# Two input loads issued first, and eight matmuls of a zeroed tile ahead of the first statistics

### Which function is being tuned?

```python
def rmsnorm(x, g):
    xf = x.astype(jnp.float32)
    y = xf * lax.rsqrt(jnp.mean(xf * xf, axis=-1, keepdims=True) + RMS_EPS)
    return (y * g.astype(jnp.float32)).astype(x.dtype)

def first_block(x, mem, norm_mix_g, w_in, ...):
    h = rmsnorm(x, norm_mix_g[l])
    p = h @ w_in[l]
    ...
```

### What does the change do?

The input is loaded in two pieces of 512 KB where it was four of 256 KB, and these two issues stand ahead of all others; the first constants follow, then the vector table. The squares are still four, two of them now waiting for each load. VectorE's first instruction zeroes half of a scratch tile, and TensorE's first instructions are eight float32 matmuls (128 x 128 by 128 x 256) of that tile into the bank that the statistics use.

```diff
-        s_in = {n: sem("s_in_" + n) for n in ("x0", "x1", "x2", "x3", "mem", "vec", "con", "con2", "conr", "g", "c")}
+        s_in = {n: sem("s_in_" + n) for n in ("x0", "x1", "mem", "vec", "con", "con2", "conr", "g", "c")}
...
+        s_warm = sem("s_warm")
...
             na = nb = 0
+            for i in range(2):
+                load(f"x{i}", x[:, 4 * i:4 * i + 4, :], xT[:, 4 * i:4 * i + 4, :])
+            load("con", cst[:, 0:NCON0], con[:, 0:NCON0])
             load("vec", vc[:, :], vec)
-            for i in range(4):
-                load(f"x{i}", x[:, 2 * i:2 * i + 2, :], xT[:, 2 * i:2 * i + 2, :])
-            load("con", cst[:, 0:NCON0], con[:, 0:NCON0])
...
                     if site == "mix":
-                        e.wait_ge(*landed(f"x{n}"))
+                        e.wait_ge(*landed(f"x{n // 2}"))
...
+            v.memset(tr[3][:, 0:T], 0.0).then_inc(s_warm, 1)
             for kind, *i in jobs:
                 if kind == "lo":
...
+            e.wait_ge(s_warm, 1)
+            for _ in range(8):
+                t.matmul(stats[:, 0:T], tr[3][:, 0:P], tr[3][:, 0:T], start=True, stop=True)
             for kind, *i in jobs:
                 if kind == "part":
```

### What does the profiler show before the change?

The page is one execution under the profiler, slowest core; times in us unless marked ns, Lnnn a source line. Parts: engine busy times, 40 slices in busy tenths (PEclk is TensorE's granted clock), DMA queues, the critical chain, the costliest instruction groups (busy, mean ns, idle before and its releaser), DMA issues.

```text
span 861.4 us, 16880 instructions
## 1 busy us (share of the span) xinstructions
PE 804.8 (93%) x7058; PEld 748.7 (87%) x7058; DVE 639.3 (74%) x1286; ACT 494.4 (57%) x1014; POOL 0.2 (0%) x4
## 2 busy tenths in 40 slices
PE   4989899999999999999997699999999889999988
PEld 3868899998999999999996578888888879978888
DVE  4486988887778899988887867777867768954454
ACT  4676754454547666665447555364746456567762
POOL 0000000000000000000000000000000000000000
PEclk9999999999999999999999999999999989999999
DMA  8532575776455566645893422221424237844211
GB/s 338 228 103 94 194 263 184 264 270 245 147 175 176 193 240 245 221 159 200 275 333 135 147 63 91 94 100 49 142 72 165 75 138 270 294 170 147 98 50 50
DMA packets 22684, 148.50 MB, mean 172 GB/s; under 512 B 2640, under 2 KB 3024, under 8 KB 6480
## 3 DMA queue, kind: packets, MB, share of 16 engines
q1 hardware_dynamic: 22608, 147.43, 48.1%
HBM read 146.37 MB, written 1.05 MB: 171 GB/s over the span
## 4 chain that ended last, share of the span: by engine, by line
PE 75%; DVE 15%; ACT 8%; issue 1%; DMA 1%; SPq 0%; DVEq 0%; ACTq 0%
PE ps L2000 55%; DVE wlo L1493 4%; DVE raw L1514 2%; PE pp L2241 1%; PE pp L2188 1%; PE pp L2261 1%; DVE tmp L1490 1%; PE pp L2220 1%; PE pp L2256 1%; PE pp L2179 1%; DVE vt L1490 1%; PE pp L2156 1%; PE pp L2345 1%; PE pp L2356 1%; DVE mqk L1490 1%
## 5 line engine op out<-in xcount | busy, mean ns | idle before, releaser
L1493 DVE TENSOR_TENSOR wlo<-raw,whi 128x512 fp32r<-128x512 f32 (+2 forms) x436 | 273.9, 659 | 16.9 <-ACT whi L1094 16.4
L1094 ACT ACTIVATE whi<-raw 128x512 fp32r<-128x512 f32 (+2 forms) x436 | 238.8, 600 | 3.3 <-DMA raw<-wst 2.5
L2000 PE MATMUL ps<-p0hi,whi 128*128 128x256 f32 x1128 | 195.2, 294 | 5.5 <-ACT p0hi L1144 3.3
L2000 PE MATMUL ps<-p0hi,wlo 128*128 128x256 f32 x1128 | 182.8, 283 | 5.2 <-DVE wlo L1493 5.2
L2000 PE MATMUL ps<-p0lo,whi 128*128 128x256 f32 x1128 | 182.9, 283 | 1.1 <-DVE p0lo L1493 0.9
L2000 PEld LDWEIGHTS ps<-p0hi,whi 128*128 128x128 f32 x1128 | 156.4, 192 | 18.5 <-issue 9.8
L2000 PEld LDWEIGHTS ps<-p0hi,wlo 128*128 128x128 f32 x1128 | 155.5, 192 | 6.5 <-DVE wlo L1493 6.5
L2000 PEld LDWEIGHTS ps<-p0lo,whi 128*128 128x128 f32 x1128 | 155.4, 191 | 1.8 <-DVE p0lo L1493 1.7
L1514 DVE CUSTOM_DVE_ANT_0 raw<-raw,cact,vc 128x1024 f32<-128x1024 f32 x64 | 81.8, 1278 | 0.0
L2000 PE MATMUL ps<-zhi,wlo 128*128 128x256 f32 x176 | 31.1, 280 | 0.6 <-DVE wlo L1493 0.6
L1108 ACT ACTIVATE tr<-x 128x512 f32<-128x512 f32 x16 | 10.1, 632 | 37.4 <-DVE x L1646 24.3
(11 more groups left out here) (348 smaller groups left out, 1239.0 us busy)
## 6 DMA issues: line engine op xcount, KB each, us to landing
raw<-wst SPq DMA_DIRECT2D x125, 1024.0 KB, 4.9
raw<-wsd SPq DMA_DIRECT2D x16, 704.0 KB, 4.2
x<-xT SPq DMA_DIRECT2D x4, 256.0 KB, 4.9
m_x<-memT SPq DMA_DIRECT2D x1, 1024.0 KB, 7.8
outT<-x SPq DMA_DIRECT2D x4, 256.0 KB, 2.3
cact<-cB SPq DMA_DIRECT2D x1, 512.0 KB, 13.7
cst<-con SPq DMA_DIRECT2D x1, 356.0 KB, 12.1
smo<-conr SPq DMA_DIRECT2D x1, 320.0 KB, 11.6
```

The costliest lines, as they stand in the source:

```text
L1094: act.activation(whi[n % NHL][:, a:b], raw[k % NRAW][:, a:b], ACT.Copy).then_inc(*tick("hi"))
L1493: return v.tensor_tensor(lo, src, hi.bitcast(F32), ALU.subtract)
L2000: ins = t.matmul(o, l, r, start=part == 0 and k0 == 0 and half == "hh" and c == 0 and q == 0, stop=part == 3 and not more and half == turn ...
```

### How long did it take before?

| what | value |
|---|---|
| median of 3 runs | 862.5 us |
| lowest, highest | 861.46 us, 868.9 us |
| the profiled execution's own time | 863.13 us |
| its span | 861.4 us |
| TensorE matmul busy | 804.8 us (93%) |
| VectorE busy | 639.3 us (74%) |
| ScalarE busy | 494.4 us (57%) |
| share of TensorE on the chain that ended last | 75% |

### Did it help?

The kernel needs nearly the same time, 0.3% less.

The changed kernel takes 862.5 us, the median of 20 executions (860.38 to 865.34). The runs of the kernel before that were made beside it bring its own executions to 20 as well: median 865.3 us (861.46 to 868.9). The ratio is 0.997, with a 95% interval of 0.9957 to 0.9983. Of 865.3 us that is a gain of 2.6 us, between 1.5 and 3.7 us. The profiled execution took 861.76 us, with a span of 860.0 us (861.4 us before).

The account below looks back on a forecast made before the run. The first 15 us were taken as bound by the wait chain from the fourth input load to the reciprocal root. Input 1.3 us plus pace 1.2 us gave 2.5 us off 862.5 us: 860.0 us, range 857.8 to 863.2.

Parts of the forecast that it names:

- The starting value of the sum: Whole kernel: the time before the change, taken as 862.5 us, from which the saving of 2.5 us was subtracted.
- The input: Start of the kernel: last input piece lands near 6.0 us, not 7.36; ones matmuls start near 7.6, not 8.96: 1.3 us.
- The pace: First norm's three ones matmuls: if eight earlier matmuls have raised TensorE's pace, they save about 1.2 us of 2.97 us.
- The prediction's own figure for the eight: Eight added matmuls at the start: 0.85 us each, 6.8 us from about 1.2 us on.
- Nothing counted for the first product: First product: no gain, as TensorE idles some 2 us before it and VectorE and ScalarE feed it at about slow pace.
- the lead reaches the end: Behind the reciprocal root TensorE works 22 us without a break, so an earlier start should move all that follows.
- The strongest way to the other side: Kernel start: pace never rises, eight matmuls hold TensorE until 9.8 us, ones start 0.9 us later: 863.4 us.

### Why the prediction missed the time and had the saving

The main cause of the measured gain: the first norm's reciprocal root starts 2.46 us earlier (9.47 us, was 11.93 us), 1.09 us because the input has landed earlier and 1.37 us because the three matmuls that sum its squares against a tile of ones (the ones) run at TensorE's fast pace. The matmuls behind the first three products (the gate matmuls) start 2.82 us earlier, 34.66 us where it was 37.48 us, and 20 executions of each kernel give a gain of 2.6 us (1.5 to 3.7 us).

**The starting value of the sum failed.** The prediction took 2.5 us off 862.5 us, the median of three executions, and said 860.0 us. Twenty executions of the kernel before have a median of 865.3 us, and only four of them are at 862.5 us or below, two of these among the first three: an unlucky draw. The term that was mis-sized is that base, by 2.8 us; the range of 857.8 to 863.2 us still held 862.5 us, but the same sum from 865.3 us would have said 862.8 us. The times before had the warning in them: three executions from 861.46 to 868.9 us, a spread three times the saving.

**The input: 1.3 us forecast, 1.1 us measured.** The prediction put the last piece near 6.0 us and the ones near 7.6 us. The squares of the second piece began at 6.26 us and the ones at 7.87 us. With the new loads alone the ones started 1.02 us earlier. What the prediction did not see is that the old loads scatter: in three executions with them the ones started at 8.53, 8.96 and 9.28 us, in five with the new loads, one for each of five kernels, between 7.82 and 7.94 us.

**The pace: 1.2 us forecast, 1.37 us measured.** Eight matmuls of a zeroed tile while the input is on its way brought TensorE from its slow level (1.2 GHz) to the fast one (2.4 GHz) in time. With eight or ten of them the ones fill 1.59 to 1.60 us in the traces of five kernels, with either set of loads; without them, or with four instead of eight, 2.96 to 2.97 us in three. The Trainium skill's page "TensorE: Matmul & The Clock Gate" says under "What's actually happening" that "the default state is throttled, and activity releases the throttle"; these traces agree, 2.97 us against 1.60 us for the same three matmuls. The same section of the Trainium skill says that how many matmuls stay slow changes from run to run; the traces agree here too, as the same eight matmuls took 5.56, 5.89, 6.24 and 6.33 us in one execution each of four kernels. The prediction's own figure for the eight, 6.8 us from 1.2 us on, would have ended them at 8.0 us, 0.4 us behind its own start of the ones, and it left that out; it did no harm, as the pace rose during the eight. The two terms missed by some 0.2 us in opposite directions, so it is luck that the sum of 2.5 us came so near the 2.46 us at the root.

**Nothing counted for the first product: right in its reason, short by 0.36 us in this trace.** The pace did fall again behind the root, as forecast from a similar idle time late in the kernel: granted clock 0.50 between 12.5 and 15.8 us. Six more zero matmuls that kept the pace up there moved the gate matmuls from 34.66 to 34.69 us, so that fall cost nothing: VectorE and ScalarE feed the product in any case. But the fast pace came back by 16.4 us, where before it came at 21 us, and TensorE then ends the product right behind its feeders instead of trailing them: the lead grows from 2.46 to 2.82 us. This is not shown to be the eight matmuls' doing. With the new loads alone the pace came back by 17.4 us, and the lead grew by 0.35 us as well. With the whole change and fillers at a later norm it came back near 18.5 us, and the lead grew by 0.12 us. With four matmuls in place of eight it came back at 20.7 us, and the lead did not grow (1.07 us at the root, 1.00 us at the gate matmuls). In all these traces the growth goes with the moment at which the pace returned.

**That the lead reaches the end holds on average, not in one pair of traces.** The 2.6 us of the twenty executions fit the 2.82 us. In the two profiled executions the lead was 2.59 us at 680 us and 0.73 us at 690 us, because TensorE stayed slow for longer behind a lull in the changed kernel's execution. The lead came back in part, to 1.4 us at the end, as the next slow stretch was the shorter one.

**The strongest way to the other side did not come.** In it the pace never rises, and the eight matmuls start at 3 us and hold TensorE until 9.8 us. They started at 1.18 us, as soon as the tile was zeroed, and ended at 7.07 us, 0.80 us before the ones.

What stays open: the two terms are shown apart in the traces of the start, but not in the times. With the new loads alone twelve executions gave a ratio of 0.9989 (0.9975 to 1.0004). With the eight matmuls and the old loads the trace shows the ones at the fast pace, but twelve executions gave a ratio of 1.001 (0.9988 to 1.0032); ten matmuls in the same place gave 0.9979 (0.996 to 0.9999). Whether that is the scatter of later lulls, the pace falling in some executions before the ones, or something that these matmuls cost later was not settled. The lull near 680 us was long in four of the five traces with eight or more zero matmuls at the start and short in all three with none or four, too few to tell chance from cause.

### What carries over to other kernels?

When the first real matmuls stand on the critical path behind a load, a zeroed tile and some float32 matmuls in that idle time can make them run at the fast pace, as here; count the gain on those matmuls alone, and nothing where another engine feeds TensorE at the slow pace anyway. Check that the fillers end before the input can be used, and that there are enough of them: four did nothing, eight did it in four traces. Of ten, with two records each, the first fourteen records were slow, until 7.3 us, so eight leave little to spare. For a change worth 0.3%, take the base from many executions, and place a lead by points along the chain: one pair of spans showed half of it.

### What did the runs show of the hardware?

- The granted clock of the profile says 1.00 for the first 20 us of the kernel before, while its matmuls ran at the slow pace: the three ones matmuls filled 2.97 us, and 1.60 us where they were fast. A stretch ahead of the first change of the clock is to be judged by the duration of its matmuls. The row of before for the stretch that reads 0.50 after:

```profile
12.50:15.80 3.30, 1.25 (x4) 0.98 (x5) 2.40 (x6) 2.22 (x5) 0.00 (x0) 1.00 0.99 409
```

- The same lull, at the same instructions, kept TensorE slow for more matmuls in some traces and for fewer in others; between the profiled executions of before and after that moved the lead by 1.86 us at 680 to 690 us, more than either term of the change.
- With four loads of 256 KB behind another table the ones started between 0.43 us earlier and 0.32 us later than in the trace of before, on the same load instructions (three executions, each of another kernel); with two of 512 KB issued first their start lay within 0.12 us in five.
